# Taking TensorE's 64x64 weighted products 1.5 slots behind the dot instead of 3, with six diagonals instead of four

## The chip, the cores and the metric

The kernel runs on one core of one Trainium2 chip. The metric is the device time of one launch in microseconds. A core has a matrix engine (TensorE, PE in the rows; its weight loads are PEld), a vector engine (VectorE, DVE), a scalar engine (ScalarE, ACT), GpSimd (POOL) and SyncE (SP, whose rows read SPq). Each engine takes its instructions strictly in the order in which they are written; semaphores order the engines among each other. Sixteen DMA engines move data between HBM and the core's memory.

## What is computed

One layer of a streaming encoder for a prompt of 1024 tokens and a sample of 32: a modulated RMSNorm, one input projection, gated DeltaNet and differential attention side by side, an output projection, and then a mixture of 16384 experts of one neuron each ("PEER"), which is where the change lies:

```
def one(xb):
    qh = (xb @ w_q).reshape(PEER_BLOCK, PEER_HEADS, 2, PEER_HALF)
    sc = jnp.einsum('thpd,hpnd->thpn', qh, sub_keys).astype(F32)
    ...
    top_s, pos = lax.top_k(cand_s, PEER_TOPK)
    eidx = jnp.take_along_axis(cand_i, pos, axis=-1)
    gate = jax.nn.softmax(top_s, axis=-1)
    u = jnp.take(u_tab, eidx, axis=0)
    act = jax.nn.gelu(jnp.einsum('thkd,td->thk', u, xb).astype(F32), approximate=False)
    coef = (gate * act).astype(xb.dtype)
    vv = jnp.take(v_tab, eidx, axis=0)
    return jnp.einsum('thk,thkd->td', coef, vv)
```

Each token picks 8 x 16 = 128 experts. Each expert has a row u (1024 floats) and a row v (1024 floats). The output is the sum of v times gelu(u . x) times the gate.

## The kernel before

**Tiles and slots.** The tokens lie in nine tiles: eight of 128 tokens of the prompt, and the sample, whose 32 tokens are laid out four times over the partitions. A tile has 128 slots (`NSLOT`), the ninth 32: 1056 slots in all. In a slot every token of the tile gets one of its experts. Slot c goes through five steps:

1. POOL issues one indirect DMA that gathers 128 rows of 8 KB (u and v side by side), 1.05 MB in all, into buffer c mod 7 of `uvbuf` (line 2059, `RING = 7`). It waits first until slot c - 7 has given its buffer back (`v_free`).
2. DVE multiplies u by the token's row and sums (line 2230, "the dot").
3. ACT applies gelu (line 2130), multiplies by the gate (line 2132) and writes a diagonal matrix of the 64x64 kind into one of `DIAGS` buffers (line 2139); for that it waits until the product `DIAGS` before is done.
4. PE multiplies v by the diagonal, which adds coefficient times v into PSUM: four matmuls with 64 tokens by 512 columns (line 2193), shown in the trace as eight records. The last gives the buffer back (`v_used`).
5. For 151 of the slots (`on_dve`) DVE does the weighting itself (line 2216), two slots behind the dot, and gives the buffer back.

**Stages.** The kernel begins with four blocks of its own for the first four tiles' norms, projection, DeltaNet and attention. Then comes the function `stream`, in which the experts' 1056 slots run from end to end, and the rest of the layer is woven between them: the routers of tiles 1 to 3 from slot 4 (class `Router`; its query products are line 1815 and its scores line 1801), the projection of tiles 4 to 8 from slot 115 (`Projection`, lines 2547 and 2550), their DeltaNet from slot 221 (`Delta`, lines 2829 to 2911), their attention from slot 334 (`Attention`, lines 1433 to 1490), and from slot 477 on the routers of tiles 4 to 8.

**What sets the order.** All of it is written out when the program is built. A part is a generator that yields places, in units of slots, and emits instructions between them; `weave` takes the part with the least place, and `Between.upto` first emits each slot that is due:

```
    def due(self, k):
        return min([k + self.lag] + [e + 0.5 for e in self.ends if e > k])
```

For POOL, DVE and ACT the lag is 0: slot k stands ahead of everything with a place above k. For PE the lag is `LAG`, so product k stands behind all of PE's other work with places up to k + `LAG`, but ahead of place e + 0.5, where e is the first slot of the next tile. `LAG` also sets when DVE takes up the finished tile: `finish` multiplies the sum by the modulation at place `LAG + 0.5` (line 2254, which waits for ACT's copy out of PSUM, line 2162) and adds the residual at `LAG + 2.5` (line 2258).

## Time and profile before

| | |
|---|---|
| median of 3 runs | 3952.06 us (3951.24 to 3958.66) |
| span of the profiled execution | 3936.0 us |
| PE busy, mean granted clock | 2827.2 us (72%), 0.802 |
| DVE busy | 2461.3 us (63%) |
| ACT busy | 1515.0 us (38%) |
| moved by DMA | 1303.86 MB, mean 331 GB/s |
| gathers (line 2059) | 1056, the first at 709.7 us, the last at 3895.6 us |

The profiled execution is given by its span, from its first instruction to its last; 16.1 us lie between that and the median. In the rows further down a wait is put down to the instruction or the DMA whose semaphore ended it; "issue" means that nothing the profile shows was waited for. The granted clock is given as a share of TensorE's full 2.4 GHz. A row of the timeline gives the start, the duration, the engine, the line, the operation, out<-in, the number of records merged and, in brackets, how long the engine sat idle before and what ended it.

### The profile page before, as it was taken

The page shows a single profiled execution, that of the slowest core. Times are in us where ns is not written, and L with a number is a line of the kernel's source. Part 1 is how long each engine was busy: PE and PEld are TensorE (multiplying, and loading weights), DVE is VectorE, ACT ScalarE, POOL GpSimd, SP SyncE. Part 2 cuts the span into 40 slices and gives each one's busy share as a digit, 9 for nine tenths or more (in the row PEclk, how much of TensorE's full clock was granted, in tenths as well). Part 3 has the DMA queues.
Part 4 walks back from the last instruction along what each step waited for, and adds up shares of the span by engine and source line. Part 5 has one row for each costly group of instructions (what it writes and reads, how often), then busy time and mean ns, then how long its engine had stood idle before and what let it go on. Part 6 is the DMA issues. An engine that isn't in the chain of part 4 may idle for free.

```text
span 3936.0 us, 44810 instructions
## 1 busy us (share of the span) xinstructions
PE 2827.2 (72%) x14811; PEld 1309.3 (33%) x14811; DVE 2461.3 (63%) x5383; ACT 1515.0 (38%) x4412; POOL 1202.4 (31%) x1160
## 2 busy tenths in 40 slices
PE   7989688378769876874577766487677667668665
PEld 2437444244245423551233334041132124114110
DVE  0336345479879557885777675756656756755664
ACT  2223232234347324543465442433443343343333
POOL 0003100233444323333322232333433333333342
PEclk9999799688789888996788887586677678668766
DMA  9233332899999799889987889899999999999997
GB/s 354 104 140 112 123 139 84 319 374 351 383 387 394 309 349 383 302 319 355 372 303 266 295 337 363 337 417 415 421 413 413 421 416 413 422 421 418 413 385 308
DMA packets 235103, 1303.86 MB, mean 331 GB/s; under 512 B 25862, under 2 KB 30238, under 8 KB 98683
## 3 DMA queue, kind: packets, MB, share of 16 engines
q0 software_dynamic: 156016, 1120.64, 71.1%
q1 hardware_dynamic: 75146, 170.27, 11.7%
q10 hardware_dynamic: 3712, 10.09, 0.7%
q8 instruction: 121, 1.98, 0.2%
q14 instruction: 108, 0.88, 0.1%
HBM read 1270.18 MB, written 35.05 MB: 332 GB/s over the span
## 4 chain that ended last, share of the span: by engine, by line
DMA 32%; PE 25%; DVE 13%; ACT 6%; issue 4%; POOL 1%; SPq 1%; another core or an unknown queue 0%; DVEq 0%; ACTq 0%; POOLq 0%
DMA uvbuf<-in_peer_uv,idx 26%; PE PS L2193 9%; DVE uvbuf L2230 6%; PE PS L1815 4%; PE PS L2550 4%; DMA uvbuf<-in_peer_uv,idx_s 2%; PE PS L1490 2%; DMA wq<-in_peer_wq 1%; DVE yacc L2216 1%; PE PS L2547 1%; PE PS L1801 1%; PE PS L1462 1%; DMA ckeys<-rest_scratch 1%; POOL uvbuf L2059 1%; ACT dots L2132 1%
## 5 line engine op out<-in xcount | busy, mean ns | idle before, releaser
L2059 POOL DMA_INDIRECT uvbuf<-in_peer_uv,idx x1024 | 1096.3, 1071 | 1988.2 <-PE PS L2193 1697.8
L2193 PE MATMUL PS<-uvbuf,diag 64*64 64x512 f32 x7240 | 1259.5, 792 | 488.6 <-ACT diag L2139 463.4
L2230 DVE SCALAR_TENSOR_TENSOR uvbuf<-uvbuf,PS 128x1024 f32<-128x1024 f32 x544 | 664.2, 1221 | 531.0 <-DMA uvbuf<-in_peer_uv,idx 475.4
L2230 DVE SCALAR_TENSOR_TENSOR uvbuf<-uvbuf,h2e 128x1024 f32<-128x1024 f32 x512 | 621.4, 1220 | 298.8 <-DMA uvbuf<-in_peer_uv,idx 297.6
L2130 ACT ACTIVATE dots<-dots 128x1 f32<-128x1 f32 x1056 | 213.5, 202 | 1509.9 <-DVE uvbuf L2230 1507.9
L2193 PEld LDWEIGHTS PS<-uvbuf,diag 64*64 64x64 f32 x7240 | 242.1, 161 | 1221.7 <-ACT diag L2139 1031.4
L1815 PEld LDWEIGHTS PS<-h2T,wq 128*128 128x128 f32 x2304 | 289.9, 200 | 211.8 <-issue 166.9
L1815 PE MATMUL PS<-h2T,wq 128*128 128x128 f32 x2304 | 328.5, 293 | 42.8 <-ACT h2T L1755 22.8
L2139 ACT ACTIVATE diag<-ident,dots 128x64 f32<-128x64 f32 x905 | 314.8, 348 | 49.0 <-PE PS L2193 19.6
L2132 ACT ACTIVATE dots<-dots,gate 128x1 f32<-128x1 f32 x1024 | 301.2, 294 | 33.3
L483 PE MATMUL PS<-w_in_sb,hT 128*128 128x512 f32 (+1 forms) x512 | 202.1, 553 | 3.7 <-DVE hT L508 2.7
L2216 DVE SCALAR_TENSOR_TENSOR yacc<-uvbuf,dots,yacc 128x1024 f32<-128x1024 f32 x147 | 188.5, 1282 | 0.1
L1490 PE MATMUL PS<-wout,mT 128*128 128x512 f32 x288 | 146.0, 642 | 27.8 <-ACT mT L1378 25.5
L2550 PE MATMUL PS<-wst,hT 128*128 128x512 f32 x320 | 143.2, 604 | 0.0
L1433 PE MATMUL PS<-KT,qrows 64*128 64x512 f32 (+4 forms) x240 | 79.3, 623 | 79.3 <-DVE sc L1534 39.5
L483 PEld LDWEIGHTS PS<-w_in_sb,hT 128*128 128x128 f32 x512 | 93.0, 192 | 110.9 <-issue 107.8
L2130 ACT ACT_TABLE_LOAD x82 | 105.2, 1283 | 40.3 <-DVE uvbuf L2230 38.9
L1801 PE MATMUL PS<-keysT,qhT 128*128 128x128 f32 x288 | 53.5, 344 | 70.8 <-ACT qhT L1760 70.8
L2547 PE MATMUL PS<-hT,wst 128*128 128x272 f32 x384 | 96.5, 405 | 0.0
L1490 PEld LDWEIGHTS PS<-wout,mT 128*128 128x128 f32 x288 | 53.9, 203 | 102.2 <-issue 77.8
L2550 PEld LDWEIGHTS PS<-wst,hT 128*128 128x128 f32 x320 | 60.6, 193 | 79.4 <-issue 79.4
L2547 PEld LDWEIGHTS PS<-hT,wst 128*128 128x128 f32 x384 | 72.7, 195 | 28.7 <-issue 13.8
(446 smaller groups left out, 3234.4 us busy)
## 6 DMA issues: line engine op xcount, KB each, us to landing
wq<-in_peer_wq SPq DMA_DIRECT2D x12, 2048.0 KB, 36.5
uvbuf<-in_peer_uv,idx POOLq DMA_INDIRECT x1024, 11.3
w_in_sb<-in_w_in SPq DMA_DIRECT2D x7, 2048.0 KB, 18.5
wst<-in_w_in SPq DMA_DIRECT2D x7, 2048.0 KB, 27.1
wada<-in_w_ada SPq DMA_DIRECT2D x5, 2048.0 KB, 14.6
wq<-in_w_ada SPq DMA_DIRECT2D x5, 2048.0 KB, 10.8
sh<-pre_scratch SPq DMA_DIRECT2D x12, 768.0 KB, 5.7
wout<-in_w_out SPq DMA_DIRECT2D x2, 4096.0 KB, 24.3
```

The source lines that it names most:

```text
L483: last = pe.matmul(PS[:, n % 6, 0:w], hT[:, p, k, :], g["w_in"][:, k, c:c + w], start=(k == 0), stop=(k == DC - 1))
L1490: last = pe.matmul(PS[:, self.YB, :], mT[:, k, :], self.wout[:, k, c * 512:(c + 1) * 512], start=(k == 0), stop=(k == DC - 1))
L1815: last = pe.matmul(PS[:, self.QBANK[b % len(self.QBANK)], j * P:(j + 1) * P], self.weights(c, n), self.h2T[:, c, :], start=(c == 0), stop= ...
L2059: pool.indirect_dma_start(out=g["uvbuf"][:, c % RING, :], out_offset=None, in_=d["peer_uv"], in_offset=bass.IndirectOffsetOnAxis(ap=at, ax ...
L2130: act.activation(g["acts"][:, of], g["dots"][:, of], ACT.Gelu).then_inc(f["gelu"], 1)
L2132: act.activation(g["coef"][:, of], g["acts"][:, of], ACT.Copy, scale=by).then_inc(f["coef"], 1)
L2139: act.activation(g["diag"][:, at % DIAGS, :], g["ident2"][:, :], ACT.Copy, scale=g["coef"][:, of]).then_inc(f["diag"], 1)
L2193: last = pe.matmul(PS[out, r, :], g["diag"][tokens, (at - 1) % DIAGS, :], g["uvbuf"][tokens, c % RING, D + h * 512:D + (h + 1) * 512], sta ...
L2216: dve.scalar_tensor_tensor(g["yacc"][:, :], rows, by, g["yacc"][:, :], ALU.mult, ALU.add).then_inc(f["summed"], 1)
L2230: dve.scalar_tensor_tensor(g["uvbuf"][:, c % RING, 0:D], g["uvbuf"][:, c % RING, 0:D], 1.0, h2, ALU.mult, ALU.mult, accum_out=g["dots"][:, ...
L2547: last = pe.matmul(PS[:, b, 0:half], self.w[:, order % 2, j, i % 4 * P:(i % 4 + 1) * P], self.hT[:, j, x * half:(x + 1) * half], start=(j ...
L2550: last = pe.matmul(bank, self.hT[:, j, i * P:(i + 1) * P], self.w[:, order % 2, j, :], start=(j == 0), stop=(j == DC - 1))
```

## The change

Three numbers change, and nothing is added or removed:

```
-DIAGS = 4
+DIAGS = 6
 HELD = FRONT
-LAG = 3
+LAG = 1.5
...
 def on_dve(c):
 
-    return 3 * LAG < c % NSLOT < NSLOT - 1 and any(a <= c < b and c % few in some for a, b, few, some in EVERY)
+    return 9 < c % NSLOT < NSLOT - 1 and any(a <= c < b and c % few in some for a, b, few, some in EVERY)
```

The last edit keeps the value 9 that `3 * LAG` had, so DVE weights the same 151 slots. ACT's, POOL's and SP's instructions stand in the same order as before; ACT's waits for a free diagonal reach two products further back. PE's products move ahead of other work, and two of DVE's instructions for each finished tile move 1.5 places up.

**PE at the start of DeltaNet** (slots 225 to 240). `gw`, `rhs` and `rows_kept` are DeltaNet's tiles; four matmuls of line 2193 are one slot. Before:

```order
L2550 MATMUL PS<-wst,hT 128x512 x14
L2193 MATMUL PS<-uvbuf,diag 64x512 x32
L2817 MATMUL PS<-gw,tri 128x20
L2818 MATMUL PS<-gw,ones 128x20
L2193 MATMUL PS<-uvbuf,diag 64x512 x12
L2829 MATMUL PS<-rhs,ones 128x512
L2830 MATMUL PS<-rhs,ones 128x512
L2193 MATMUL PS<-uvbuf,diag 64x512 x12
L2834 MATMUL PS<-ident,rows_kept 128x128 x4
```

Now:

```order
L2550 MATMUL PS<-wst,hT 128x512 x4
L2193 MATMUL PS<-uvbuf,diag 64x512 x36
L2817 MATMUL PS<-gw,tri 128x20
L2818 MATMUL PS<-gw,ones 128x20
L2193 MATMUL PS<-uvbuf,diag 64x512 x12
L2829 MATMUL PS<-rhs,ones 128x512
L2830 MATMUL PS<-rhs,ones 128x512
L2193 MATMUL PS<-uvbuf,diag 64x512 x8
L2834 MATMUL PS<-ident,rows_kept 128x128 x4
```

The products of slots 233 and 234 stood behind lines 2829 and 2830; now they stand ahead of them.

**PE in DeltaNet's first levels** (slots 240 to 246). `lb`, `zz`, `T` and `U` are the tiles of the triangular inverse. Before:

```order
L2849 MATMUL PS<-qT,kT 128x128 x4
L2897 MATMUL PS<-ident,lb 128x128 x4
L2193 MATMUL PS<-uvbuf,diag 64x512 x12
L2897 MATMUL PS<-T,lb 128x128 x4
L2910 MATMUL PS<-zz,U 128x128
```

Now:

```order
L2849 MATMUL PS<-qT,kT 128x128 x4
L2193 MATMUL PS<-uvbuf,diag 64x512 x4
L2897 MATMUL PS<-ident,lb 128x128 x4
L2193 MATMUL PS<-uvbuf,diag 64x512 x4
L2897 MATMUL PS<-T,lb 128x128 x4
L2193 MATMUL PS<-uvbuf,diag 64x512 x8
L2910 MATMUL PS<-zz,U 128x128
```

Products now stand one by one between the steps of a level, the first of them ahead of the level's own first matmul.

**DVE at the end of tile 1** (slots 256 to 261), in DeltaNet too, as one piece of the difference:

```order
 L3051 TENSOR_TENSOR lb<-bm,lvl 128x512
 L2989 TENSOR_TENSOR kgT<-kbT,egb 128x512
+L2254 TENSOR_TENSOR yacc<-yacc,g 128x1024
 L2230 SCALAR_TENSOR_TENSOR uvbuf,dots<-uvbuf,h2e 128x1024
 L3067 TENSOR_TENSOR T<-T,PS 128x256
...
 L2996 TENSOR_TENSOR qgT<-qT,egb 128x512
-L2254 TENSOR_TENSOR yacc<-yacc,g 128x1024
 L2999 TENSOR_TENSOR kd<-rows_kept,ek 128x512
```

The scaling of the finished tile now stands two dots earlier, ahead of the dot of slot 258.

## Rows read from the trace of the kernel before

**Rows 1.** Windows: stretch, length, each engine's busy us, granted clock, DMA share, GB/s.

```profile
748.00:1078.00 330.00, 250.55 (x1738) 135.05 (x1736) 267.24 (x871) 125.56 (x373) 129.68 (x109) 0.82 0.96 375
1078.00:1446.00 368.00, 315.87 (x1198) 174.31 (x1190) 266.52 (x399) 167.31 (x529) 130.51 (x108) 0.89 0.92 359
1446.00:1828.00 382.00, 259.02 (x1776) 158.95 (x1776) 285.89 (x530) 173.22 (x471) 137.27 (x120) 0.86 0.89 340
1828.00:2364.00 536.00, 359.06 (x1692) 161.00 (x1692) 370.40 (x602) 263.07 (x679) 164.49 (x146) 0.79 0.84 318
2364.00:2511.00 147.00, 77.16 (x500) 46.62 (x500) 103.68 (x302) 41.23 (x116) 40.56 (x37) 0.67 0.84 326
2511.00:3827.00 1316.00, 931.05 (x5296) 306.24 (x5288) 824.73 (x1921) 514.25 (x1652) 502.88 (x533) 0.74 1.01 415
```

**Rows 2.** Line 2230's dots in the first four stretches: the count is behind x.

```profile
L2230 DVE SCALAR_TENSOR_TENSOR uvbuf<-uvbuf,h2e x108: 1201/1224/1282, 748.0 to 1077.1; 128x1024 f32<-128x1024 f32 x108
...
L2230 DVE SCALAR_TENSOR_TENSOR uvbuf<-uvbuf,h2e x107: 1162/1224/1281, 1077.1 to 1443.6; 128x1024 f32<-128x1024 f32 x107
...
L2230 DVE SCALAR_TENSOR_TENSOR uvbuf<-uvbuf,h2e x114: 1161/1218/1254, 1446.3 to 1827.6; 128x1024 f32<-128x1024 f32 x114
...
L2230 DVE SCALAR_TENSOR_TENSOR uvbuf<-uvbuf,h2e x143: 1161/1218/1246, 1827.6 to 2360.5; 128x1024 f32<-128x1024 f32 x143
```

**Rows 3.** Chain that ended last by line, the first four stretches of Rows 1 in order.

```profile
by line: DMA uvbuf<-in_peer_uv,idx 31.3%; PE PS L1815 17.4%; PE PS L2193 14.8%; DVE uvbuf L2230 10.7%; PE PS L1801 3.7%; DVE scr L1953 2.7%; DVE scr L1957 2.7%; another core or an unknown queue 2.4%; issue 2.4%; DVE ef L1960 2.0%; DVE ti L1
...
by line: PE PS L2550 38.5%; PE PS L2547 11.3%; PE PS L2193 7.1%; DMA uvbuf<-in_peer_uv,idx 6.8%; DVE uvbuf L2230 5.7%; PE PS L2528 4.7%; DVE yacc L2216 4.6%; issue 4.4%; ACT L2130 2.1%; DVE hT L2593 2.1%; DVE accT L2611 1.8%; ACT L2471 1.0%
...
by line: DMA uvbuf<-in_peer_uv,idx 15.2%; issue 9.2%; DVE uvbuf L2230 8.3%; PE PS L2193 5.7%; PE PS L2910 5.6%; PE PS L2911 5.2%; PE PS L2897 4.2%; DVE lb L3051 3.6%; DMA onorm<-in_gdn_onorm 3.4%; DVE U L3068 3.3%; DMA out_new_gdn_s<-S 3.1%
...
by line: DMA uvbuf<-in_peer_uv,idx 13.3%; PE PS L1490 12.1%; issue 11.2%; PE PS L1462 6.6%; DMA ckeys<-rest_scratch 6.4%; PE PS L2193 6.3%; DVE uvbuf L2230 6.3%; PE PS L1433 4.7%; DMA ckeys<-in_cache_k 4.7%; ACT sc L1340 4.1%; DVE sc L1534 
```

**Rows 4.** Waits (total us, times, longest), stretches 748, 1446 (four rows) and 1828.

```profile
DVE uvbuf L2230 <- DMA uvbuf<-in_peer_uv,idx: 63.1, 49, 5.6
...
ACT diag L2139 <- PE PS L2193: 19.6, 15, 5.1
...
POOL uvbuf L2059 <- PE PS L2193: 198.2, 62, 9.0
...
DVE uvbuf L2230 <- DMA uvbuf<-in_peer_uv,idx: 33.7, 29, 3.9
DVE T L3067 <- PE PS L2911: 30.3, 19, 5.3
PE PS L2193 <- ACT diag L2139: 29.6, 9, 11.7
...
DVE uvbuf L2230 <- DMA uvbuf<-in_peer_uv,idx: 68.2, 35, 14.7
```

**Rows 5.** Gathers from issue to landing, stretches 1446:1828 and 1828:2364.

```profile
DMA to landing us min/median/max: 5.4/8.4/17.4
...
DMA to landing us min/median/max: 5.4/9.0/18.8
```

**Rows 6.** Timeline at the start of DeltaNet, slots 233 to 235.

```profile
1487.38 0.35 ACT L2139 ACTIVATE diag<-ident,dots 128x64 f32<-128x64 f32 x1
...
1493.81 2.07 PE L2829 MATMUL PS<-rhs,ones 128*128 128x512 f32 x2 [9.55 <-DVE rhs L2963]
...
1497.52 2.88 PE L2193 MATMUL PS<-uvbuf,diag 64*64 64x512 f32 x24
```

**Rows 7.** Timeline while tile 0's slots share PE with the next router.

```profile
871.76 2.05 PE L1815 MATMUL PS<-h2T,wq 128*128 128x128 f32 x16
...
873.75 1.09 PE L2193 MATMUL PS<-uvbuf,diag 64*64 64x512 f32 x8
```

**Rows 8.** Timeline at the end of tile 1.

```profile
1562.72 1.22 DVE L2230 SCALAR_TENSOR_TENSOR uvbuf<-uvbuf,h2e 128x1024 f32<-128x1024 f32 x1
1563.55 2.40 ACT L2162 ACTIVATE yacc<-PS 64x512 f32<-64x512 f32 x4 [4.45 <-PE PS L2198]
```

## The prediction

> **What bounds the kernel now.** I read first the windows by stage, then the chain of waits in each, then the waits for the gathers, then single slots on the timeline.
>
> The windows [rows 1] split the run. From 2511 us on the DMA engines are 101% busy at 415 GB/s: 1316 us in which PE (931 us busy) and DVE (825 us) have time to spare. Nothing that only hands buffers back earlier can shorten that. What lies ahead of 748 us holds almost none of the edited work. So the change can act between 748 and 2511 us, where the gathers run at 318 to 375 GB/s. In those stretches lie 108, 107, 114 and 143 dots [rows 2], so a slot takes 3.06, 3.44, 3.35 and 3.75 us there, and about 4.2 us in the last 147 us.
>
> A slot's buffer goes round a ring of seven: gather, dot, product, next gather. So each microsecond by which a buffer is given back sooner takes a seventh of a microsecond off a slot, but only while the ring is what ends last. The chain [rows 3] tells how often it is. In the third and fourth stretch the gather itself is the largest item (15.2% and 13.3%), but it is only one leg of the ring. A gather takes 8.4 and 9.0 us from issue to landing [rows 5], and seven slots take 23.5 and 26.2 us, so the leg is 0.36 and 0.34 of the ring. The ring then holds 0.152/0.36 = 42% and 0.133/0.34 = 39% of those stretches, if the chain stays on it for whole rounds. The second stretch is different: lines 2550, 2547 and 2528, PE's own projection, hold 54.5% of the chain, and the gather 6.8%. The first is mixed, with the gather at 31.3% and the router's line 1815 at 17.4%.
>
> **The products move earlier.** Take slot 233. Its diagonal starts at 1487.38 and is done 0.35 us later. PE then sits idle, in all 9.55 us, for DVE's `rhs` at line 2829, which stands ahead of the product, and starts the product only at 1497.52 [rows 6]. In the new order this product stands ahead of line 2829, so it could run 9.8 us earlier, in time in which PE did nothing. That is the kind of delay that the smaller lag removes. POOL waits for such products 198.2 us in the third stretch alone [rows 4].
>
> How many products move? A product moves only if other PE work stands between its old place and its new one. Matching the n-th product in both orders, 61 of 108 move in tile 0 after the first seven slots, 32 of 35 in the projection (71 of its 106 slots are weighted on DVE and don't move), 71 of 88 in DeltaNet (113 slots), 84 of 100 in attention until slot 477 (143 slots). Each gives its buffer back up to 1.5 slots sooner. Spread over all slots that is 0.85, 0.45, 0.94 and 0.88 slots, of the ring's seven: 12%, 6%, 13.5% and 12.6%.
>
> The sum by stretch:
>
> First, 748 to 1078: while the router's products run, PE works 2.05 us on sixteen records of line 1815 and then 1.09 us on a weighted product, and a slot takes 3.0 us there [rows 7]: PE paces, and an earlier place in its row adds no time to it. Line 1815's work stays. The DMA engines are already 96% busy [rows 1], so 4% or 13 us are free unless the same busy share can move more bytes. I take -10. Bounds: 0, and -34 if the rate rose from 375 to 418 GB/s, about what the saturated stretch shows (330 x 43/418).
>
> Second, 1078 to 1446: PE is busy 316 of 368 us, and line 2550 paces. By the same reckoning as above the ring holds about 0.068/0.41 = 17% (leg estimated at 9.9 of 24 us from its neighbours), and 368 x 0.17 x 0.06 = 4. I take -4; bounds 0 and -20.
>
> Third, 1446 to 1828: 382 x 0.42 x 0.135 = 22, so -22. The cap is what DVE now waits for gathers, 33.7 us [rows 4].
>
> Fourth, 1828 to 2364: 536 x 0.39 x 0.126 = 26, so -26. The cap is 68.2 us [rows 4].
>
> Fifth, 2364 to 2511: nothing. The router of tile 4 loads its 8 MB of weights once attention has left, and its routing must end before slot 512 can be gathered. The steady stretch behind it: nothing, as above.
>
> What comes next where a gather is no longer late is DVE itself: it is busy 286 of 382 and 370 of 536 us [rows 1], so its own work would leave room for all of the third and fourth term.
>
> **The finished tile on DVE.** Line 2254 moves ahead of two dots and waits for ACT's four copies. At the end of tile 1 these end at 1565.95, while DVE started the dot of slot 258 at 1562.72 [rows 8]. In the new order DVE waits until 1565.95 and scales for 1.22 us before that dot, so it comes 4.4 us later, of which 1.22 were due anyway. The queue behind DVE's wait is that dot and DeltaNet's line 3067, for which PE then waits. Such ends lie at three places before 2364 us; I take +2 each, +6, with bounds 0 and +12. In the saturated stretch DVE waits for a gather before nearly every dot, and that idle time hides the four other ends. Line 2258 moves too, but the residual it waits for lands about with the gather of the slot ahead of it: nothing.
>
> **Six diagonals.** ACT waits for a free diagonal 19.6 us in the first stretch, 15 times [rows 4]; PE then lags by more than the four diagonals. ACT is busy 126 of 330 us there, and the product for which the diagonal is meant stands behind PE's other work anyway. Worth nothing by itself; bounds -5 and 0. With products 1.5 slots behind, even four would rarely be short.
>
> **Sum:** -10 - 4 - 22 - 26 + 6 = -56. The profiled span of 3936 becomes 3880, and with the 16 us that lie around it, 3896 us.
>
> **A rule against it.** PE's granted clock is 0.89 in the projection, where it hardly rests, and 0.74 in the saturated stretch, where each product waits for its diagonal [rows 1]; its two levels are 1.2 and 2.4 GHz. The Trainium skill, "TensorE: Matmul & The Clock Gate", section "HAM oscillation — how this bites in real kernels", says that waits between groups of matmuls let the array fall back to the low clock, so that each group starts cold. The trace agrees as far as those two stretches show it.
>
> **Rivals.**
>
> Clock: PE, closer to the diagonals, waits between products as in the saturated stretch, and the clock falls to 0.74 in the first two stretches as well. That costs where PE paces: 316 x (0.89/0.74 - 1) = 64 us times the 54.5% of the chain gives 35; 251 x (0.82/0.74 - 1) = 27 times 36% (lines 1815, 2193 and 1801) gives 10. The result is 3896 + 45 = 3941. Against it: products move into gaps that exist, as at 1487 us, and rarely open new ones. Of the 187 moved in the last three stages, the diagonal was ready before the PE work that it now precedes in 180. The rule named above would go this way.
>
> Absorbed: gathers are issued sooner but land no sooner, since other gathers and the weights are ahead of them, or DVE's woven work takes up the time. Then -56 becomes about 0 and the ends of tiles remain: 3952 + 0 to 6, so 3955. For it: DMA shares of 84 to 96% and DVE at 75 to 81% in the first and third stretch. Against it: DVE's waits for gathers are real, 165 us in the three stretches of rows 4.
>
> Slower: the moved products stand in front of the chain of DeltaNet's levels and attention's scores. DeltaNet has 5 x 7 levels with two groups of PE work in most, some 65 groups; if each gets one product of 1.25 us in front of it that used to stand behind, and this chain paces the stretch, that is 81 us, and the third term's 22 are gone. 3896 + 81 + 22 = 3999. It wins once over 56 us of such delay reach the path, some 45 of the 155 products that move in the third and fourth stretch. For it: DVE already waits 30.3 us for line 2911, 19 times [rows 4], and the second order excerpt shows products cutting into a level. Against it: PE is idle 123 of 382 us there, the waits of products on diagonals are only 29.6 us, and the number of products per level is unchanged.
>
> Large: the ring paces more than the chain shows, as one late gather starts many short waits. Both caps whole and half of the first bound: -34 - 68 - 17 - 4 + 6 = -117, so 3835.
>
> That the change doesn't do what it says is partly so: of 905 products, 429 change place, and 172 of those lie in the saturated stretch.
>
> **How the numbers follow.** Forecast (3842 to 3944, the named terms in some mix) 0.66; large, below 3842, 0.07; clock 0.05; absorbed 0.09; slower 0.13. A measurement of this kernel can tell some 0.2% or 8 us from no change. Faster: 0.66 + 0.07 + 0.02 of the clock's = 0.75. Same: 0.03 of the clock's and the 0.09 = 0.12. Slower: 0.13. The range 3842 to 3960 leaves out the large case and some two thirds of the slower one, about 0.16; with the forecast's own uncertainty that is the 2 in 10.
>
> **What would show it.** In the profile after: the stretch between slot 512 and slot 1024 still 1316 us long at 415 GB/s; the product of slot 233 ahead of line 2829; POOL's wait for line 2193 clearly below 198 us in the third stretch and DVE's waits for gathers below 33.7 and 68.2; the projection's length nearly unchanged; DVE waiting on line 2162 at line 2254; no wait of line 2139 for line 2193. It is wrong if DVE's waits for lines 2911, 1462 or 1433 grow by as much as those for gathers fall, if the clock falls in the projection, or if the saturated stretch changes length.

## The result, and the profile after

| | before | after |
|---|---|---|
| median of 5 runs each | 3951.24 us (3942.0 to 3958.66) | 3927.5 us (3922.13 to 3929.8) |
| ratio, 95% interval | | 0.9945 [0.9929, 0.9962] |
| span of the profiled execution | 3936.0 us | 3927.5 us |

The change takes 0.55% off, about 22 us, with an interval of 15 to 28. The forecast was 3896, so 56 us off. The direction is right and the time lies in the range, but the gain is well under half of what the sum said.

One number of the prediction has to be set right first, since the comparison by stretch rests on it. The profiled run of after took 3929.19 us with a span of 3927.5: only 1.7 us lie around the span. The "16 us around it" were mostly the distance between a short execution and the median. So I compare stretches with two more profiled executions that do what the kernel before did: the kernel before once more (3944.5 us) and a kernel that differs from it by its six diagonals alone (3943.0, first experiment).

The windows of after, by the same dots as before (slots 7, 115, 221, 334, 477, 512, 1024); the columns are stretch, length, busy us of PE, PEld, DVE, ACT and POOL, granted clock, DMA share and GB/s; they stand against [rows 1]:

```profile
748.00:1066.00 318.00, 249.56 (x1744) 133.92 (x1740) 266.95 (x873) 125.85 (x374) 119.74 (x107) 0.83 0.98 392
1066.00:1438.00 372.00, 316.35 (x1183) 174.31 (x1176) 265.69 (x398) 163.29 (x521) 126.94 (x108) 0.88 0.92 354
1438.00:1825.00 387.00, 266.21 (x1788) 160.16 (x1786) 283.75 (x527) 174.76 (x477) 140.39 (x120) 0.83 0.89 336
1825.00:2353.00 528.00, 359.18 (x1684) 156.18 (x1684) 369.93 (x603) 262.73 (x679) 168.17 (x145) 0.79 0.85 322
2353.00:2506.00 153.00, 78.64 (x500) 45.88 (x504) 103.16 (x302) 40.61 (x116) 42.12 (x36) 0.68 0.82 316
2506.00:3817.00 1311.00, 935.59 (x5296) 291.39 (x5288) 825.29 (x1920) 514.53 (x1653) 502.46 (x532) 0.76 1.01 416
```

Three stretches became shorter and three longer. Since a stretch differs by 1 to 3 us between executions of one kernel, and attention by 8 (over all seven profiles with the old lag there and DVE's slots unchanged it takes 536.6 to 547.3 us), here are means of three profiled executions on each side (before, before once more, six diagonals alone; after and the two kernels of the first experiment that have the small lag), each stretch taken from dot to dot:

| stretch | before | after | difference | forecast |
|---|---|---|---|---|
| tile 0, slots 7 to 115 | 329.2 | 319.1 | -10.1 | -10 |
| projection, 115 to 221 | 368.4 | 371.6 | +3.1 | -4 |
| DeltaNet, 221 to 334 | 382.5 | 387.7 | +5.2 | -22 |
| attention, 334 to 477 | 541.3 | 528.6 | -12.7 | -26 |
| router, 477 to 512 | 145.1 | 152.5 | +7.4 | 0 |
| saturated, 512 to 1024 | 1316.5 | 1311.7 | -4.8 | 0 |

They add up to -12, some 10 us less than the medians differ by; the profiled executions of before were all on the short side of its runs. The signs and places are what the table is for. The sizes are taken further down from timed kernels.

The waits. First the gathers, against [rows 4]. Waits of after in the first four stretches (who waits, for whom, total us, times, longest):

```profile
DVE uvbuf L2230 <- DMA uvbuf<-in_peer_uv,idx: 46.7, 40, 2.0
...
DVE uvbuf L2230 <- DMA uvbuf<-in_peer_uv,idx: 61.9, 34, 7.4
PE PS L2193 <- ACT diag L2139: 17.2, 5, 6.7
DVE sss L2633 <- ACT accT L2452: 12.2, 2, 10.9
DVE accT L2606 <- ACT cS L2472: 10.8, 2, 9.5
DVE accT L2606 <- ACT yT L2433: 8.9, 2, 5.5
...
POOL uvbuf L2059 <- PE PS L2193: 123.9, 54, 10.8
POOL uvbuf L2059 <- DVE yacc L2216: 92.2, 22, 16.8
PE PS L2193 <- ACT diag L2139: 48.3, 19, 20.2
DVE T L3067 <- PE PS L2911: 38.3, 20, 5.0
DVE uvbuf L2230 <- DMA uvbuf<-in_peer_uv,idx: 18.9, 13, 3.9
DVE gw L2926 <- DMA onorm<-in_gdn_onorm: 15.7, 1, 15.7
...
PE PS L2193 <- ACT diag L2139: 55.0, 16, 15.1
DVE ob L1569 <- PE PS L1462: 34.6, 15, 8.3
DVE uvbuf L2230 <- DMA uvbuf<-in_peer_uv,idx: 34.2, 20, 7.5
```

Everything that the prediction asked of the gathers happened. DVE waits for them 46.7 us in place of 63.1, 18.9 in place of 33.7, and 34.2 in place of 68.2; in the projection, too, 61.9 in place of 82.7, though that stretch became longer. POOL waits for line 2193 in DeltaNet 123.9 us in place of 198.2. And the last row of [rows 4] for a diagonal that isn't free (19.6 us) is gone. But the time came back at other waits. In DeltaNet DVE waits for PE's line 2911 38.3 us instead of 30.3, and once 15.7 us for `onorm`, where it was 7.2 before; PE waits for a diagonal 48.3 us, 19 times, where it was 29.6 and 9 times. POOL, which takes its waits in order, now stands 92.2 us at slots that DVE weights. The same waits before, which were not among the rows so far (projection, DeltaNet, attention):

```profile
DVE sss L2633 <- ACT accT L2452: 9.4, 2, 8.2
DVE accT L2606 <- ACT cS L2472: 6.8, 2, 5.5
PE PS L2193 <- ACT diag L2139: 0.5, 1, 0.5
...
POOL uvbuf L2059 <- DVE yacc L2216: 24.1, 14, 8.2
DVE gw L2926 <- DMA onorm<-in_gdn_onorm: 7.2, 1, 7.2
...
PE PS L2193 <- ACT diag L2139: 26.8, 6, 15.4
DVE ob L1569 <- PE PS L1462: 26.4, 12, 5.7
```

In the projection PE did not wait for diagonals at all (0.5 us), and now does for 17.2. Lines 2606 and 2633, which wait for ACT's copies of PE's sums, go from 16.2 to 31.9 us.

The chain by line in DeltaNet and attention, against the last two of [rows 3]:

```profile
by line: issue 12.3%; DVE uvbuf L2230 10.1%; PE PS L2193 9.0%; DMA uvbuf<-in_peer_uv,idx 5.9%; PE PS L2911 5.8%; PE PS L2910 5.8%; PE PS L2897 4.3%; DVE U L3068 3.8%; DVE lb L3051 3.5%; DMA onorm<-in_gdn_onorm 3.1%; DVE yacc L2216 2.7%; DVE
...
by line: PE PS L1490 13.6%; issue 13.1%; PE PS L2193 8.0%; PE PS L1462 7.8%; DVE uvbuf L2230 7.5%; DMA ckeys<-rest_scratch 6.7%; DMA uvbuf<-in_peer_uv,idx 6.6%; ACT sc L1340 6.3%; PE PS L1433 5.5%; DVE mx L1544 3.8%; DVE sc L1534 2.8%; ACT 
```

The gather's leg falls from 15.2% to 5.9% of one and from 13.3% to 6.6% of the other, in us 58 to 23 and 71 to 35. That is 71 us off this leg of the chain. The two stretches together become 8 us shorter (table above). So the chain did leave the gathers, as foreseen, and found another path that is nearly as long.

**The place that the prediction took as its example.** The product of slot 233, timeline of after against [rows 6]:

```profile
1486.04 0.35 ACT L2139 ACTIVATE diag<-ident,dots 128x64 f32<-128x64 f32 x1
...
1486.44 1.98 PE L2193 MATMUL PS<-uvbuf,diag 64*64 64x512 f32 x8 [4.97 <-ACT diag L2139]
1488.89 1.98 PE L2193 MATMUL PS<-uvbuf,diag 64*64 64x512 f32 x8 [0.47 <-ACT diag L2139]
...
1489.36 0.94 POOL L2059 DMA_INDIRECT uvbuf<-in_peer_uv,idx  x1 [4.39 <-DVE yacc L2216]
1491.19 0.97 POOL L2059 DMA_INDIRECT uvbuf<-in_peer_uv,idx  x1 [0.30 <-PE PS L2193]
...
1491.96 2.08 PE L2829 MATMUL PS<-rhs,ones 128*128 128x512 f32 x2 [1.09 <-DVE rhs L2963]
...
1507.80 0.69 DVE L2978 TENSOR_TENSOR kbT<-kT,PS 128x512 f32<-128x512 f32 x1 [3.75 <-ACT kT L2768]
1508.41 1.22 DVE L2230 SCALAR_TENSOR_TENSOR uvbuf<-uvbuf,h2e 128x1024 f32<-128x1024 f32 x1
```

It starts at 1486.44, 0.05 us after its diagonal, and so does that of slot 234 at 1488.89: both ahead of line 2829, as forecast, 11.1 us earlier than the 1497.52 of before. The gather of slot 240, which takes this buffer, is the POOL row at 1491.19. It was issued at 1499.00 before, so 7.8 of these microseconds arrive there; most of the rest goes because POOL first stands 4.39 us at slot 239, whose buffer DVE gives back with its own weighting of slot 232. Slot 240's dot starts at 1502.82 (before 1509.27), 6.5 us earlier. But already slot 241, landed at 1505.29, waits until 1508.41, since DVE stands 3.75 us at line 2978, for ACT's `kT`. The data is early and DVE is not there.

Over all slots the same holds. By the trace a buffer that PE gives back was held after the end of its dot, in the mean, 9.16 us in DeltaNet and 11.94 in attention before, and 5.30 and 7.81 after: 3.9 and 4.1 us less, a little more than the 0.94 and 0.88 slots of 3.4 and 3.8 us that the prediction reckoned with. But from landing to dot, data now lies 6.32 and 7.78 us, where it was 2.80 and 4.16: 3.5 and 3.6 us more (means over the slots whose landing the profile tells: 182 of the 256 before, 109 after). Some nine tenths of the time that the buffers came back sooner went into that gap.

### The profile page after: what moved, and what is told of

The parts are those of the page before. It is cut to its first block, busy times and chain, and to the rows that moved or that the text cites. A ratio compares the mean times of both kernels' runs of the same rounds, so it can differ in the third digit from the quotient of the medians.

```text
span 3927.5 us, 44808 instructions
## 1 busy us (share of the span) xinstructions
PE 2845.0 (72%) x14811; PEld 1288.6 (33%) x14811; DVE 2457.5 (63%) x5383; ACT 1511.6 (38%) x4412; POOL 1197.9 (31%) x1160
## 4 chain that ended last, share of the span: by engine, by line
DMA 32%; PE 23%; DVE 14%; ACT 7%; issue 4%; SPq 1%; POOL 0%; another core or an unknown queue 0%; DVEq 0%; ACTq 0%; POOLq 0%
DMA uvbuf<-in_peer_uv,idx 27%; PE PS L2193 8%; DVE uvbuf L2230 6%; PE PS L2550 4%; PE PS L1815 3%; PE PS L1490 2%; DMA uvbuf<-in_peer_uv,idx_s 2%; DVE yacc L2216 1%; DMA wq<-in_peer_wq 1%; PE PS L1462 1%; ACT dots L2132 1%; ACT diag L2139 1%; DMA ckeys<-rest_scratch 1%; ACT sc L1340 1%; ACT L2130 1%
## 5 line engine op out<-in xcount | busy, mean ns | idle before, releaser
L2193 PE MATMUL PS<-uvbuf,diag 64*64 64x512 f32 x7240 | 1286.2, 801 | 643.5 <-ACT diag L2139 610.7
L1433 PE MATMUL PS<-KT,qrows 64*128 64x512 f32 (+4 forms) x240 | 79.0, 645 | 63.2 <-DVE sc L1538 34.6
L421 ACT ACTIVATE stage<-PS 128x512 f32<-128x512 f32 (+1 forms) x32 | 17.4, 544 | 160.1 <-PE PS L483 159.6
## 6 DMA issues: line engine op xcount, KB each, us to landing
uvbuf<-in_peer_uv,idx POOLq DMA_INDIRECT x1024, 12.8
```

The lines of the kernel that those rows point to most:

```text
L2193: last = pe.matmul(PS[out, r, :], g["diag"][tokens, (at - 1) % DIAGS, :], g["uvbuf"][tokens, c % RING, D + h * 512:D + (h + 1) * 512], sta ...
```

## The experiments

The expectations give their theories letters. A is that of the prediction: the ring of buffers and the waits for gathers pace the stretches with woven work. The others say in each place what paces instead, or where a gain is lost again. All ratios are against the kernel before.

**Which of the edits does it.** Three kernels, each with one part:

```
lag_only:    DIAGS = 4, LAG = 1.5
diags_only:  DIAGS = 6, LAG = 3
pe_only:     after, but DVE's finish at its old places
-            yield LAG + 0.5
+            yield 3.5
-            yield LAG + 2.5
+            yield 5.5
```

> LAG = 1.5 with the four diagonals of before. Theory A (the whole effect is that PE's products stand earlier, and at that distance four diagonals are never short): the changed kernel's time, 0.9945 of before, some -22 us, within 4 us of it; ACT's line 2139 waits for line 2193 for under 3 us in all. Rival B (the fifth and sixth diagonal carry part of the gain, since ACT now runs closer to PE in bursts): between 0.997 and 1.000 of before, with ACT waiting at line 2139 for 10 us or more.

> Six diagonals with LAG = 3. Theory A: the same as before within 0.2%, as the product stands behind PE's other work whenever its diagonal was written; ACT's 19.6 us of waits at line 2139 in the first stretch go and nothing else does. Rival B: 5 us or more faster than before.

> The changed kernel, but DVE's two instructions for a finished tile stay at their old places 3.5 and 5.5. Theory A (they cost what the prediction put on them, +6 us): 6 us faster than the changed kernel, 0.993 of before; DVE waits at line 2254 for at most 1 us in all. Rival C (earlier places also let ACT and POOL finish the tile earlier, or the waits cost nothing): within 2 us of the changed kernel. Rival D (these waits took a large part of the missing 32 us): 15 us or more faster than the changed kernel.

> The kernel before, profiled once more, to see by how much the same stretches differ between two executions. Slot 7 to slot 512 took 1763 us in the first profile. If the first profile was a short one (its span is 14 us under the median of the runs), it takes 5 to 15 us more here, and the places where it does are the woven stages between slots 7 and 512, not the saturated one behind them. If the stages are stable, each is within 2 us of the first profile.

Measured: the lag alone 3928.56 us, 0.9946 [0.9932, 0.9959]; the diagonals alone 3949.01, 0.9997 [0.9987, 1.0007]; without DVE's move 3932.71, 0.9951 [0.9936, 0.9965]; the kernel before once more, one execution, 3946.26. Its slots 7 to 512 take 1768 us, 5 more than in the first profile, and the excess is in attention. The whole gain is the lag's. Six diagonals are worth nothing, with either lag, though ACT's wait for them (18.8 us, 15 times, in the first stretch of the kernel before once more) is gone with six. With the small lag and four diagonals that wait is 5.5 us in the first stretch, in two instances (A had under 3, B 10 or more). And the +6 us that I put on DVE's earlier `finish` were not found: with that edit undone the kernel is not faster. The timeline of after at the end of tile 1, against [rows 8], shows why:

```profile
1559.41 2.40 ACT L2162 ACTIVATE yacc<-PS 64x512 f32<-64x512 f32 x4 [1.46 <-PE PS L2198]
...
1561.91 1.22 DVE L2254 TENSOR_TENSOR yacc<-yacc,g 128x1024 f32<-128x1024 f32 x1 [2.39 <-ACT yacc L2162]
...
1563.05 1.22 DVE L2230 SCALAR_TENSOR_TENSOR uvbuf<-uvbuf,h2e 128x1024 f32<-128x1024 f32 x1
```

DVE does wait, 2.39 us. But ACT's copies start 4.1 us earlier than before (1559.41, not 1563.55), because the tile's last product, too, is no longer 3 slots behind. The dot of slot 258 starts at 1563.05, where it was 1562.72. I had moved DVE's instruction and left what it waits for in its old place.

**Does the ring pace at all?** A buffer less, with either lag; and half the bytes of a gather, with either lag:

```
ring6:  -RING = 7
        +RING = 6
half:   +            if c >= RING:
        +                rows, out = rows.rearrange("n (two c) -> (n two) c", two=2), out[:, 0:D]
```

In the second pair the gathers from slot 7 on fetch u alone. v is left out, and the products weigh whatever lies in the buffer.

> The kernel before with six gather buffers in place of seven, LAG = 3. In the two woven stretches (DeltaNet 381 to 384 us, attention 537 to 543 us before) data lie landed 2.9 and 4.2 us on average before DVE takes them; one slot less in the ring takes 3.4 and 3.8 us of that away. Theory A (the ring holds 42% and 39% of these stretches, as the prediction had it): DeltaNet +25 us, attention +35 us, the saturated stretch +5 to +20 us, in all 60 to 100 us slower. Theory B (DVE's woven chain paces both, the ring touches them only in bursts): DeltaNet and attention each +5 to +20, in all 30 to 60 us slower.

> The changed kernel with six gather buffers, LAG = 1.5. Here data lie landed 6.3 and 7.8 us ahead of DVE in DeltaNet and attention with seven buffers, so about 3 and 4 us would be left. Both theories: much nearer to its seven-buffer form than the kernel before is. Theory A: 20 to 40 us slower than the changed kernel, 40 or more better than ring6_before. Theory B: DeltaNet within 4 us of its 388 and attention within 8 us of its 528, in all 10 to 25 us slower than the changed kernel, and the smaller lag is worth 40 to 70 us at six buffers against 22 at seven.

> The kernel before, but from slot 7 on a gather brings only the first 4 KB of a row (v is left out, the product works on old data), so the transfers are half as long and hardly a gather should be late between slots 7 and 512. This gives the length of the stages without the ring. Theory A: DeltaNet 382 - 34 = 348 us, attention 541 - 68 = 473 us, projection 368 - 40 or less, since DVE's waits for gathers vanish and nothing takes their place. Theory B: DeltaNet at least 370 us and attention at least 515 us, because DVE then waits for lines 2911, 1462, 1490 and for DMAs of the stage instead. Both: the saturated stretch falls from 1316 us to between 900 and 1000, where PE and the router pace it.

> The changed kernel with the same half gathers. With the ring out of the way the lag can only cost. Theory A (the smaller lag costs nothing by itself): every stretch within 2 us of half_before. Theory B (products now stand ahead of stage matmuls whose results DVE and ACT wait for): DeltaNet 4 to 12 us longer than in half_before, the first router of tile 4 (slots 477 to 512) 3 to 8 us longer, attention 0 to 8 us longer.

| kernel | us | ratio |
|---|---|---|
| six buffers, lag 3 | 4062.8 | 1.0278 [1.0252, 1.0305] |
| six buffers, lag 1.5 | 3960.93 | 1.0026 [1.0015, 1.0037] |
| half the bytes, lag 3 | 3457.01 | 0.8749 [0.873, 0.8767] |
| half the bytes, lag 1.5 | 3433.05 | 0.8688 [0.8664, 0.8712] |

With six buffers the lag is worth 102 us, with seven 22; theory B had put it at 40 to 70, A at 40 or more. The seventh buffer is worth 112 us at the old lag, above what either theory gave (60 to 100, 30 to 60), and 33 at the new, within A's 20 to 40 and above B's 10 to 25. By place neither holds as written: at the old lag DeltaNet is 13 us longer (A: 25, B: 5 to 20), attention 30 (A: 35, B: 5 to 20) and the saturated stretch 45 (A: 5 to 20). So the ring is not linear, a seventh of the hold per slot. A kernel leaves it behind with the seventh buffer, or with the shorter hold, and what comes after that is small. Windows of the saturated stretch, six buffers with lag 3 and with lag 1.5:

```profile
2511.00:3700.00 1189.00, 802.45 (x4606) 272.95 (x4604) 742.06 (x1769) 448.94 (x1423) 436.10 (x449) 0.73 0.97 395
```

```profile
2511.00:3700.00 1189.00, 840.86 (x4880) 272.08 (x4880) 748.18 (x1716) 469.36 (x1500) 456.69 (x472) 0.78 1.01 416
```

At lag 3 six buffers can't keep the DMA engines full (395 GB/s), at lag 1.5 they do (416): 48 of the 102 us lie there, 30 in attention. With seven buffers the first was at 415 anyway.

The half gathers land in 5.3 us instead of 8.4 (median in DeltaNet, half bytes with lag 3):

```profile
DMA to landing us min/median/max: 4.2/5.3/9.5
```

Cutting 3.1 us off the gather's leg takes DeltaNet from 382.5 us (mean of before) to 360.3 and attention from 541.3 to 506.8: 22 and 34 us less. Theory A wanted 348 and 473, its rival at least 370 and 515, so neither is confirmed as written. The 22 us are just what I had expected of a cut of like size in the ring by the lag, and there the lag gave nothing. To see why, the two stretches have to be cut once more. Lengths in us between dots; "before" and "lag 1.5" are ranges over the four full kernels with the old lag there (before, before once more, six diagonals alone, `early_only`) and over the four with the small one from slot 221 to 476 (`lag_only`, `pe_only`, after, `mixed_only`):

| slots | before | lag 1.5 | half, lag 3 | half, lag 1.5 |
|---|---|---|---|---|
| 221 to 240, the handover and DeltaNet's start | 61.6 to 63.0 | 61.4 to 65.3 | 51.9 | 54.3 |
| 240 to 280, DeltaNet's first levels | 129.6 to 133.4 | 136.2 to 139.9 | 134.2 | 138.8 |
| 280 to 334, its end | 188.8 to 189.9 | 182.7 to 185.0 | 174.3 | 172.2 |
| 334 to 400, attention's start | 238.6 to 241.3 | 242.4 to 245.3 | 222.3 | 227.5 |
| 400 to 477, its end | 298.0 to 306.5 | 283.6 to 286.4 | 284.5 | 277.6 |

In the first row half the bytes take off 10 us, where the load of `onorm` lands 7.4 us after its issue in place of 13.0; the lag has no such effect on it. So 10 of the 22 us in DeltaNet are the handover's. In the second row half the bytes bring nothing: gathers don't pace there, and the small lag costs 5 to 7 us, with full gathers and with half ones alike. In the last row the small lag takes off 18 us, as much as half the bytes do: there the ring paces a part of the time. Products give buffers back 4.8 us sooner there (7.72 us after the end of the dot, 12.55 before); had the ring paced always, that would by estimate be 4.8 x 77/7 = 53 us. In between it gains 5 and loses 4, where half the bytes take off 15 and 18. Half the bytes also free the DMA engines for attention's own loads, so a part of those 15 and 18 is not the ring's. The prediction's ring is real, but it lies in a part of the two stretches, and in the rest the lag has only its price.

The expectation for half gathers, that with the ring out of the way the lag can only cost, failed for the whole kernel: the small lag still takes 24 us off. By the profiles it costs 6.2 us in the projection, 5.0 in DeltaNet (B: 4 to 12) and 3.0 in the router (B: 3 to 8), and attention is 1.6 us shorter (B: 0 to 8 longer). It gains 10.6 us in tile 0 (298.1 to 287.5) and 26.6 from slot 512 to 1024 (971.1 to 944.5). Windows of 748:1078, half bytes with lag 3 and with lag 1.5:

```profile
748.00:1078.00 330.00, 250.58 (x1801) 137.40 (x1793) 292.93 (x926) 138.16 (x406) 156.06 (x120) 0.85 0.69 232
```

```profile
748.00:1078.00 330.00, 250.98 (x1817) 137.82 (x1817) 301.20 (x941) 140.23 (x414) 155.77 (x124) 0.86 0.71 240
```

In tile 0 the DMA engines are 69 and 71% busy here, and the lag gains as much as with full gathers, where they are 96 and 98% busy. So the room left on them is not what sets that gain.

**Where it gains and where it costs.** Slots of one stretch alone get lag 1.5, all others 3. The base has six diagonals and DVE's `finish` in its old places, which by the first experiment changes nothing:

```
+def lag_at(k):
+    return LAG if k < PROJECT_AT else 3
...
-        return min([k + self.lag] + [e + 0.5 for e in self.ends if e > k])
+        return min([k + (lag_at(k) if self.lag else 0)] + [e + 0.5 for e in self.ends if e > k])
```

The condition is k < 115 in the first, 115 to 220 in the second, 221 to 476 in the third, 477 to 511 in the fourth, from 512 on in the fifth.

> The lag of 1.5 only for slots below 115 (tile 0), 3 elsewhere; six diagonals; DVE's two instructions at their old places. Theory A (each stretch keeps what it gains): 10 us faster than before, 0.9975. Theory B (stretches end at handovers that keep real time, so a lead is lost behind them): a lead of about 10 us at slot 115, at most 5 at slot 145 and 2 or less at slot 240, and a whole run within 4 us of before.

> The lag of 1.5 only for slots 115 to 220 (the projection), 3 elsewhere. Theory D (PE paces here, and with the smaller lag it waits for diagonals that ACT, itself held up by the stage, writes late): slot 240 comes 5 to 12 us later than before, PE waits for ACT at line 2193 for 12 us or more in the stretch against 0.5 before, and the kernel is 5 to 12 us slower, 1.001 to 1.003. Rival E (the loss seen there in the whole change is only a lead that could not be kept): slot 240 within 2 us of before, the kernel within 3 us.

> The lag of 1.5 only for slots 221 to 476 (DeltaNet and attention), 3 elsewhere. The prediction's ring shares give -48 us, 0.988. Theory B: DeltaNet's own chain paces, so DeltaNet gains 0 +- 4 us; attention gains 8 to 16; of that 0 to 5 are lost in the next 35 slots because the next router's loads start when attention has ended, not at a slot. In all 5 to 13 us faster than before, 0.997 to 0.999.

> The lag of 1.5 only for slots 477 to 511, where the next tile's routing must end before slot 512 is gathered. Theory D (the router's products now wait on PE behind slots whose diagonals are not there yet): slots 477 to 512 take 150 to 153 us against 144 to 147, and the kernel is 4 to 8 us slower, 1.001 to 1.002. Rival E (what is lost there in the whole change is lead that slots had over the stage): 145 to 147 us, and the kernel as before within 3 us.

> The lag of 1.5 only from slot 512 on, where the DMA engines show 101% busy. As predicted (nothing to gain): within 3 us of before. As the profile of the changed kernel has it (1311 us against 1316 to 1317): 4 to 6 us faster, 0.9985 to 0.999, with gathers taking 13.4 us to land in place of 12.3, since one more of them is under way, and more bytes a second.

| lag 1.5 in | us | ratio | as us of 3950 | forecast |
|---|---|---|---|---|
| tile 0 | 3938.16 | 0.9974 [0.9963, 0.9985] | -10 (-15 to -6) | -10 |
| projection | 3960.17 | 1.0025 [1.0011, 1.0038] | +10 (+4 to +15) | -4 |
| DeltaNet and attention | 3928.78 | 0.9952 [0.9939, 0.9965] | -19 (-24 to -14) | -48 |
| router of tile 4 | 3954.26 | 1.0007 [0.9994, 1.0019] | +3 (-2 to +8) | 0 |
| from slot 512 on | 3940.83 | 0.9978 [0.9967, 0.9988] | -9 (-13 to -5) | 0 |

They add up to -25, with an uncertainty of about 11 us if the five errors are independent; the whole change measured -22. So the five sizes are good as they stand, and they account for the change. The prediction's shares had wanted 48 us of DeltaNet and attention, its rival B 5 to 13 of the whole kernel; 19 is neither. For the projection D was right (5 to 12 us slower). For the router of tile 4 the profile has 147.0 us, within E's 145 to 147 and under D's 150 to 153.

One theory fell here: that a stretch's lead is handed back where the next begins, whatever it was. In `early_only` slot 115 comes 12.2 us earlier than in the mean of the three profiles of before, and slots 221, 334 and 400 are still 12.2, 12.8 and 12.0 earlier. A lead gained in tile 0 travels through 285 slots of other work without loss. (At slot 477 it reads 6.8 us, behind the part of attention that differs most between executions.) In after, which has 9.9 us at slot 115 (mean of three profiles), 4.7 are left at slot 145 and none at 226. What is lost there is lost to the lag in the projection. `proj_only` shows it alone: it is within 2 us of before at slot 115 and 12.6 us behind at slot 226. The waits of the projection in `proj_only` (its lines are numbered 7 higher; 2200 is the product, 2146 the diagonal):

```profile
PE PS L2200 <- ACT diag L2146: 19.6, 6, 7.8
DVE sss L2640 <- ACT accT L2459: 12.5, 2, 11.3
DVE accT L2613 <- ACT cS L2479: 10.8, 2, 9.5
```

and in `early_only`, which has the old lag there:

```profile
DVE sss L2640 <- ACT accT L2459: 9.7, 2, 8.4
DVE accT L2613 <- ACT cS L2479: 7.2, 2, 5.9
PE PS L2200 <- ACT diag L2146: 3.2, 2, 2.7
```

PE paces the projection, and now it waits 19.6 us for diagonals that used to be ready, 3.2 with the old lag. Its queue is in order, so line 2550's matmuls, which wait for nothing, stand behind. Products that nothing needs for a while go in front of the work that decides the stretch. The last matmul of lines 2547 and 2550 (2554 and 2557 in this kernel) ends 8.5 us later in `proj_only` than in the three profiles of before. The other 4 to 5 us come behind it: SP issues the load of `onorm` 12.7 us after that matmul, in place of 7.6 to 8.8. Why the handover takes longer was not tried.

In DeltaNet's first levels (the second row of the table by pieces) the same thing is at work. Waits over 140 us from about slot 237 on, in `mixed_only`:

```profile
DVE T L3074 <- PE PS L2918: 22.9, 11, 5.9
```

and in `early_only`, old lag there, shifted by its lead:

```profile
DVE T L3074 <- PE PS L2918: 14.2, 12, 2.4
DVE uvbuf L2237 <- DMA uvbuf<-in_peer_uv,idx: 7.4, 6, 3.1
```

Waits for gathers of 7.4 us are off the list, and 8.7 us more of waits for the level's last matmul (line 2911 of the profile before) are on it. In the second half of attention nothing of that kind comes back. DVE's waits there, slots 400 to 477, before:

```profile
DVE uvbuf L2230 <- DMA uvbuf<-in_peer_uv,idx: 24.3, 15, 4.3
DVE ob L1569 <- PE PS L1462: 19.3, 7, 5.7
```

and after:

```profile
DVE ob L1569 <- PE PS L1462: 19.9, 7, 8.3
...
DVE uvbuf L2230 <- DMA uvbuf<-in_peer_uv,idx: 6.3, 7, 1.3
```

18.0 us of waits for gathers go, DVE's waits for PE stay, and the stretch from slot 400 to 477 is shorter by 14 (298.0 to 283.6 in these two profiles).

**The handover, and the slots on DVE.** Two remedies on top of after. One issues DeltaNet's three small loads (`onorm` among them, [rows 3] has it with 3.4%) at the end of the projection's weight loads, into tiles of their own, so that DVE does not stand 15.7 us for them. The other gives 80 of the 151 slots that DVE weights to PE, with either lag:

```
hoist_after:
+            self.delta.small_loads(sp)
pe_weights (after) and pe_weights_lag3 (before):
-EVERY = ((PROJECT_AT, DELTA_AT, 4, (0, 1, 2)), (DELTA_AT, ATTEND_AT, 4, (0,)), (ATTEND_AT, NSLOT * FRONT, 3, (0,)))
+EVERY = ((PROJECT_AT, DELTA_AT, 4, (0, 1, 2)),)
```

> The changed kernel, with DeltaNet's three small loads issued at the end of the projection's weight loads instead of after the handover, into tiles of their own, so that DVE's first DeltaNet instruction waits for the handover alone. In the changed kernel the lead over before is 6.8 us at slot 221 and -2 at slot 226, and DVE waits 15.7 us for those loads. Theory B (the handover in real time takes the lead): the wait falls to under 4 us, slot 240 and slot 334 come 8 to 13 us earlier than in the changed kernel, and the kernel is 5 to 13 us faster than it. Rival C (what paces DeltaNet is its chain from slot 232 on, whenever it starts): slot 240 comes earlier, slot 334 within 3 us of the changed kernel.

> The changed kernel, but DVE weights slots only in the projection; the 80 slots of DeltaNet, attention and the end of tile 3 go to PE. With the lag of 1.5 a product gives its buffer back 5.3 us after the dot in DeltaNet, DVE's own weighting only after 7.5, so DVE's help no longer helps the ring. Theory B (DVE's work and the stage's chain pace): DVE is 80 x 1.28 = 102 us less busy, and the two stretches lose 30 to 70 us, 0.977 to 0.988 of before. Theory A (the ring and PE pace): PE gets 80 x 1.3 = 104 us more, which stand ahead of stage matmuls; the kernel is within 10 us of the changed one, or slower.

> The kernel before, LAG = 3 and four diagonals, with DVE weighting only in the projection. If the gain of pe_weights (9 us over the changed kernel) needs the smaller lag: 10 to 40 us slower than before, as PE gives these 80 buffers back 12 us after the dot in attention and DVE 8, and ACT waits for its four diagonals. If DVE's work is what counts whatever the lag: 5 to 15 us faster than before.

Measured: 3922.29 us, 0.9935 [0.9921, 0.9948]; 3918.62, 0.9931 [0.9915, 0.9947]; and with lag 3 3936.99, 0.997 [0.9961, 0.9978]. The first two are 5 and 9 us under after, with intervals that overlap its own. The profile of the first shows its gain at the right place: at slot 226 it leads before by 14.1 us, where after was 2.1 behind. `mixed_only`, without the lag in the projection, has no such loss either (`onorm` keeps DVE 9.0 us, not 15.7), and its DeltaNet takes 382.6 us. So nearly all of after's +5 in DeltaNet is the handover from a projection that ended late; by itself the lag is worth nothing there, 5 to 7 lost in the first levels and 5 gained at the end. The third is the telling one. The slots on DVE hold POOL up longer since the change, so one could think that they eat the lag's gain. But with these slots on PE the lag is worth 3936.99 - 3918.62 = 18 us, and with them on DVE 22. They cost 9 to 13 us with either lag, and they explain nothing of the missing gain. Nor does the amount of DVE's work pace the two stretches. The theory that it does wanted 30 to 70 us from 102 us less work on DVE; DeltaNet and attention took 383.6 and 521.3 us, 11 less than after's means together. For the early loads B was right: 5 us at the low end of its 5 to 13, and slot 240 comes 8 us earlier.

**Lag 1.5 only where it pays, and all together.**

```
selective:
+    return LAG if not (PROJECT_AT <= k < DELTA_AT or ROUTE_AT <= k < NSLOT * FRONT) else 3
best: selective, the early loads and the slots on PE
```

> The lag of 1.5 everywhere but in the projection (slots 115 to 220) and in the router ahead of slot 512 (slots 477 to 511). Theory D: the parts add up, 12 us from tile 0, 10 from DeltaNet and attention, 5 from the saturated stretch: 25 to 32 us faster than before, 0.992 to 0.9935, and 5 to 10 us faster than the changed kernel. Rival E: within 4 us of the changed kernel (0.9945).

> selective, with DeltaNet's small loads issued early as in hoist_after and DVE weighting only in the projection as in pe_weights. If the three gains are independent (28, 8 and 9 to 15 us): 40 to 55 us faster than before, 0.986 to 0.990. If hoisting and the kept lead act on the same wait at slot 226: 33 to 42 us.

Measured: 3915.29 us, 0.9906 [0.989, 0.9921], and 3898.17 us, 0.9867 [0.9852, 0.9882]. The small lag without the projection and the router takes 37 us off, 15 more than everywhere; the table above gives -10 - 19 - 9 = -38. That is more than D had put on it (25 to 32). With the two remedies it is 52 us under the kernel before and 29 under after. That is within the 40 to 55 expected if the gains are independent. The window of `best`, cut at the times of after's slots, for the fourth stretch:

```profile
1825.00:2353.00 528.00, 381.90 (x1982) 155.37 (x1983) 315.61 (x550) 275.46 (x714) 154.35 (x141) 0.84 0.86 329
```

DVE is busy 315.61 us in the fourth where it was 369.93, and PE takes 381.90 us instead of 359.18 for it; the DMA engines move 329 GB/s instead of 322. DVE has 54 us less to do in this window, but the early loads and the slots on PE together bring the kernel only 17 us (3915.29 to 3898.17). What paces DeltaNet and attention is thus neither the gathers nor DVE's work taken alone, and which chain of engines it is was not isolated.

## Why the prediction was right in direction and wrong in size

**What bounds the kernel.** Right for the saturated stretch (DMA share 1.01, before and after), and for the projection (PE). Wrong for DeltaNet and attention, where the ring was given 42% and 39% of the time.

**Tile 0, -10.** The size came out, -10 (-15 to -6), from 375 to 392 GB/s, but the reason for it did not. I took -10 because the DMA engines were 96% busy and left that much room, and held that PE paces, where an earlier place adds no time. With half gathers they are 69% busy, and the lag still brings 10.6 us. So the agreement is luck as far as the runs show, and what the lag shortens there stays open.

**DeltaNet and attention, -22 and -26: the terms that failed.** Measured -19 (-24 to -14) for both together. The moved products and the earlier buffers were as foreseen, even a little more. What failed is "The ring then holds 0.152/0.36 = 42%" with what I made of it: a share of the chain, taken over a whole stretch and as if a shorter ring had no other price. The runs put three things in its place. The ring does not pace evenly. Spread over the slots, the prediction's shares give 8 us for slots 240 to 280, 12 for 334 to 400 and 14 for 400 to 477. Measured were a loss of 7, a loss of 4 and a gain of 18. Where it doesn't pace, products 1.5 slots behind push into the woven work's path and cost 5 to 7 us in DeltaNet's first levels and some 4 at attention's start; that they are what costs is read from the waits there, not tested by itself. And where the chain leaves the gather, it finds another path nearly as long: 71 us of the gather's leg go, 8 us of time. The cap that I set, DVE's whole waits for gathers, was no cap in that sense: DVE has 14.8 us less of them in DeltaNet, and 8.0 more at line 3067 and 8.5 more at `onorm`.

Could the trace of before have told where? The time from landing to dot was 2.80 and 4.16 us in these stretches, where it is 0.08 in the saturated one, so data often lay there before DVE came. But it does not tell where the lag pays:

| slots | landing to dot, before | the lag |
|---|---|---|
| 240 to 280 | 3.21 us | loses 7 |
| 280 to 334 | 3.15 us | gains 5 |
| 334 to 400 | 2.95 us | loses 4 |
| 400 to 477 | 5.18 us | gains 18 |

It is longest where the most was gained, and in the projection, where the lag loses 10 us, it is 1.38 us, near tile 0's 1.19. DVE's waits for gathers don't tell it either: from slot 334 to 400 they fall from 43.9 to 27.9 us, and the piece becomes 4 us longer.

**Projection, -4.** Wrong in sign: +10 (+4 to +15). I had noted that PE is busy 316 of 368 us and paces, and still asked only what the ring gains. What it costs was in the same row: an in-order engine that paces has no time to wait for a diagonal, and the smaller lag makes it wait for them (0.5 us before, 17.2 after). That is the mechanism of my rival "slower", which I had put into DeltaNet alone. In the projection it decided, in DeltaNet it took the gain away, and in attention a part of it. PE's waits for diagonals there went from 26.8 to 55.0 us, and DVE's for line 1462 from 26.4 to 34.6. Its price of 81 us for DeltaNet was far too high: 5 to 7 were seen.

**Router of tile 4, 0.** By itself +3 (-2 to +8), which can't be told from nothing. In the profiles of after this stretch is 7 us longer, and 4 of them are gone in `selective` (148.1 us), which has the old lag there. Why it costs more behind a shorter attention than alone was not settled.

**Saturated stretch, 0.** Measured -9 (-13 to -5) by `late_only`; its profile has the stretch at 1311.2 us where before has 1316. Over all profiles with seven buffers and full gathers, the eight with the old lag there have 1316.0 to 1321.0 us, the eight with the small one 1311.0 to 1313.4. "Nothing that only hands buffers back earlier can shorten that" was wrong by a little.

**DVE's finish, +6.** Not there: what it waits for moves ahead as well. **Diagonals, 0.** Right, and so was the reason.

**Clock.** This rival fell. The granted clock in the projection is 0.88 (0.89 before), in tile 0 0.83 (0.82). The 0.83 of DeltaNet looks like a fall from [rows 1]'s 0.86, but the kernel before once more has 0.83, too. In the saturated stretch it rose from 0.74 to 0.76. The Trainium skill, "TensorE: Matmul & The Clock Gate", section "HAM oscillation — how this bites in real kernels", has waits between groups of matmuls bring the array back to its low clock. PE's waits for diagonals grew from 257.4 to 336.3 us in the saturated stretch while its granted clock rose, so this case's traces do not bear the rule out as a price of this change.

**Absorbed.** I gave it 0.09, and slots 240 to 400 are this case: gathers issued and landed sooner, and the woven work takes up the time. It should have been weighed by stretch, not as one fate for the whole kernel.

**The projection from span to median.** Adding 16.1 us to a computed span was luck: the sum went by a profiled execution that was shorter than all timed runs.

**The sum.** By stretch the measured parts miss the forecast by +29 (DeltaNet and attention), +14 (projection), -6 (DVE's finish), +3 (router) and -9 us (saturated stretch), together +31 of the 34 us between -56 and -22. Two misses that go the other way hide 15 us of the first two.

## What to carry to other kernels

What a buffer that comes back sooner is worth can't be read off the chain as one share of a stretch. Two kernels that move the ring by itself told more: one buffer fewer (112 us at the long hold, 33 at the short), and gathers of half the bytes, each read in pieces of a stretch. The time that landed data lies waiting was no guide here: it was longest, 5.18 us, where the lag gained most. A lag between a producer and an in-order consumer is a price for each stage apart: where the consumer's engine paces and would wait, as PE in the projection, let the consumer come late enough not to. Idle time on that engine is no promise of a gain: PE is idle a third of DeltaNet, and the small lag brought nothing there. Here the choice by stage was worth 15 us more than the same small number everywhere.

## What was not expected of the hardware

DMA engines that are shown as 101% busy still had a little to give. With the smaller lag the gathers of the saturated stretch are issued sooner: the median from issue to landing rises from 12.8 to 13.2 us (13.3 in `late_only`). The stretch becomes 5 us shorter, 1316 to 1311, at 416 GB/s in place of 415. With six buffers and lag 3 the DMA share was still 0.97 where the rate was down to 395 GB/s, 5% below. With half the bytes of a gather and lag 3 it is 0.83 at 286 GB/s. So the busy share said little about whether there was room. Whether the additional bytes come from more gathers in flight or from more even issues was not tried.
